# A chunked recurrence with B and K side by side: one product turns both, and GpSimd multiplies the factors' upper partitions

## The diff under test

K and B are no longer multiplied in place. Before the scaling they lie together in `raw` (unit, B or K, time); scaled, they go to `homes[n]`, where each chunk has 128 adjacent columns: on partitions 0 to 63 first B, then K, on partitions 64 to 127 first K, then B. As the order differs between the halves of the partitions, each half is written by an instruction of its own. VectorE writes the lower half (64 partitions, both factors, 1536 columns); GpSimd the upper half for units 0 to 5 (1536 columns), and only one factor of it (768 columns) for units 6 and 7, where VectorE takes the other. In `keys` one product with 64 by 128 weights replaces the two with 64 by 64. In chunks 1 to 3 its moving operand is the identity with A beside it, so that K times A comes out of it: `own_keys` and `take_ka` fall away for these chunks, VectorE masks in four half-size pieces a chunk (`take_ka_beside`), and `from_v` moves from beside the inverse's product to the end of the iteration. Chunk 0 starts without a state: its product with S, the clearing of S and the first addition to it are left out.

```diff
+    def decayed(eng, n, half, x, done):
+        rows = slice(64 * half, 64 * half + 64)
+        count = x.stop - x.start
+        by = chunks(e_inv[n % 2][rows]).rearrange("p (x c) t -> p x c t", x=1).broadcast_to([64, count, N_CHUNK, CHUNK])
+        to = homes[n][rows].rearrange("p (c x t) -> p x c t", x=2, t=CHUNK)
+        eng.tensor_tensor(to[:, ::-1][:, x] if half else to[:, x], raw[rows, n, x].rearrange("p x (c t) -> p x c t", t=CHUNK), by, MUL).then_inc(done, 1)
...
+            pool.wait_ge(s["kd"], 8)
+            pool.wait_ge(s["both"], KC)
+            pool.wait_ge(s["kk_a"], 8)
+            for n in range(8):
+                pool.wait_ge(s["e_inv"], n + 1)
+                if n:
+                    pool.wait_ge(s["kb_high"], n)
+                if n == 7:
+                    pool.wait_ge(s["k_high"], 1)
+                decayed(pool, n, 1, slice(0, 2 if n < 6 else 1), s["kb_high"])
             scan.gpsimd(pool, s)
...
-                    act.wait_ge(s["b_done"], n - 1)
+                    act.wait_ge(s["kb_low"], n - 1)
+                    act.wait_ge(s["kb_high"], n - 1)
...
-                dve.tensor_tensor(K[:, d, ct], K[:, d, ct], e_inv[n % 2], MUL).then_inc(s["k_done"], 1)
-                dve.tensor_tensor(B[:, d, ct], B[:, d, ct], e_inv[n % 2], MUL).then_inc(s["b_done"], 1)
+                if n:
+                    dve.wait_ge(s["kb_low"], n)
+                if n < 6:
+                    decayed(dve, n, 0, slice(0, 2), s["kb_low"])
+                else:
+                    decayed(dve, n, 0, slice(0, 2), s["kb_low"])
+                    dve.wait_ge(s["kb_high"], n)
+                    if n == 7:
+                        dve.wait_ge(s["k_high"], 1)
+                    decayed(dve, n, 1, slice(1, 2), s["k_high"])
...
-            n = 128 if p >= N_CTX else 64
+            n = 128 if p else 64
             for q in range(4 * i, 4 * i + 4):
                 for h in range(2):
                     bank, at = k.bank[1 + 2 * i + h], 128 * (q % 4)
-                    columns = eye_and(h, r_at + SEQ * q + 64 * latent(p)) if p >= N_CTX else eye[heads[h]]
-                    pe.matmul(bank[heads[h], at:at + n], piece(B, q, h, p), columns, start=True, stop=True, skip_group_check=True)
-                    last = pe.matmul(bank[heads[1 - h], at:at + n], piece(K, q, h, p), columns, start=True, stop=True,
+                    beside = r_at + SEQ * q + 64 * latent(p) if p >= N_CTX else a_at + time_of(q, p)
+                    last = pe.matmul(bank[:, at:at + n], k_and_b(q, h, p), eye_and(h, beside) if p else eye[heads[h]], start=True, stop=True,
                                      skip_group_check=True)
...
-        own_keys(1)
...
-            for q, h in both:
+            for q, h in both if p else ():
                 last = pe.matmul(GU[heads[1 - h], col(q)], piece(A, q, h, p), S[heads[h], q], start=False, stop=True,
...
-                if more:
+                if more and p + 1 >= N_CTX:
                     from_v(p + 1, q, h)
...
-            if p + 2 < N_CHUNK:
+            if N_CTX <= p + 2 < N_CHUNK:
                 own_keys(p + 2, ahead)
             elif ahead:
                 whole_inverse(ahead, GL)
+            if p + 1 < N_CTX:
+                pe.wait_ge(s["ka"], ka_taken(p + 1))
+                for q, h in both:
+                    from_v(p + 1, q, h)
...
+        def take_ka_beside(p, i):
+            dve.wait_ge(s["kb"], 2 * p + i + 1)
+            dve.wait_ge(s["mv_mm"], p)
+            for h in range(2):
+                rows = heads[1 - h]
+                dve.tensor_tensor(Mka[rows, 4 * i:4 * i + 4], half(i, 1)[rows, 4 * h:4 * h + 4], over(k.c("scan_a", 0, 64)[rows], 4),
+                                  MUL).then_inc(s["ka"], 1)
...
-        dve.memset(S, 0.0).then_inc(s["s"], 1)
...
-        take_ka(1)
```

More of the change, by code:

```diff
@@ L1002, in scan_part @@
     V = work[:, 0:6144].rearrange("p (d n c) -> p d n c", d=2, n=N_CHUNK)
-    nb_d, xb_d, nb_p, xb_p = (work[:, 6144 + 1024 * i:6144 + 1024 * (i + 1)] for i in range(4))
-    S, tmp_p = pair(work[:, 10240:10752], 8), work[:, 10752:11008]
+    nb_d, S = apart[:, 0:1024], pair(apart[:, 1024:1536], 8)
+    xb_d, nb_p, xb_p = (work[:, 7680 + 1024 * i:7680 + 1024 * (i + 1)] for i in range(3))
+    tmp_p = work[:, 10752:11008]
     two = lambda x: x.rearrange("p (h q c) -> p h q c", h=2, q=8)
@@ L1010, in scan_part @@
     UV = [two(nb_d), two(xb_d)]
-    vr = [x[:, 768 * i:768 * i + 768] for x in (before_y, work[:, 8192:10240]) for i in range(2)]
+    vr = [x[:, 768 * i:768 * i + 768] for x in (before_y, work[:, 8704:10240]) for i in range(2)]
     n_dram = nc.dram_tensor("scan_lower", [N_CHUNK, 32, 1024], F32, kind="Internal").ap()
@@ L1149, in lower @@
             for q, h in pieces:
-                last = pe.matmul(bank[heads[1 - h], col(q)], piece(A, q, h, c), piece(B, q, h, c), start=True, stop=True,
+                last = pe.matmul(bank[heads[1 - h], col(q)], piece(A, q, h, c), kept(q, h, c, 0), start=True, stop=True,
                                  skip_group_check=True)
@@ L1187, in own_keys @@
             for q, h in both:
-                last = pe.matmul(G1[heads[1 - h], col(q)], piece(K, q, h, p), piece(A, q, h, p), start=True, stop=True,
+                last = pe.matmul(G1[heads[1 - h], col(q)], kept(q, h, p, 1), piece(A, q, h, p), start=True, stop=True,
                                  skip_group_check=True)
@@ L1270, in tensor @@
         pe.wait_ge(first["a_done"], 6)
-        pe.wait_ge(first["b_done"], 6)
+        pe.wait_ge(first["kb_low"], 6)
+        pe.wait_ge(first["kb_high"], 6)
         pe.wait_ge(first["bonus"], KC - 1)
@@ L1280, in tensor @@
             pe.wait_ge(first["a_done"], n + 1)
-            pe.wait_ge(first["b_done"], n + 1)
+            pe.wait_ge(first["kb_low"], n + 1)
+            pe.wait_ge(first["kb_high"], n + 1)
             for c in range(4):
@@ L1284, in tensor @@
         pe.wait_ge(first["r_done"], 8)
-        pe.wait_ge(first["k_done"], 8)
+        pe.wait_ge(first["k_high"], 2)
         pe.wait_ge(first["fourier"], KC)
@@ L1408, in scalar @@
         act.wait_ge(first["r_done"], 8)
-        act.wait_ge(first["k_done"], 8)
+        act.wait_ge(first["k_high"], 2)
         for ct in range(KC):
@@ L1525, in vector @@
             more = p + 1 < N_CHUNK
-            dve.wait_ge(s["z_mm"], p + 1)
+            dve.wait_ge(s["z_mm" if p else "mv_mm"], max(p, 1))
             dve.tensor_copy(Z[heads[1]], eight(GU[heads[1], :])).then_inc(s["z1"], 1)
@@ L1532, in vector @@
                 take_mr(p + 1, 0)
+            elif more:
+                take_ka_beside(p + 1, 0)
             if more:
@@ L2900, in block_one @@
     lora, w0 = k.at(32512, 1024), k.at(21504, 2 * CH)
-    A, R, K, B = four(0, ALL), four(6144, SEQ), four(10240, ALL), four(16384, ALL)
+    A, R = four(0, ALL), four(6144, SEQ)
+    raw = k.at(10240, 8 * 2 * ALL).rearrange("p (n x t) -> p n x t", n=8, x=2)
+    unit_homes = [k.free_at + at for at in (36352, *range(10240, 20992, 2 * ALL))]
+    home_of = lambda q: unit_homes[2 * (q % 4) + q // 4]
     bonus_v, Y, kk = three(25600, 4, SEQ), three(27648, 4, SEQ), three(25600, 4, ALL)
```

75 lines of the change are left out of this document (45 added, 30 removed).

## The program it belongs to

```python
def step(s, inp):
    r_t, k_t, v_t, kk_t, a_t, w_t = inp
    sa = jnp.einsum("dbhij,dbhj->dbhi", s, kk_t)
    s = (s * w_t[..., None, :] - sa[..., :, None] * (kk_t * a_t)[..., None, :]
         + v_t[..., :, None] * k_t[..., None, :])
    y = jnp.einsum("dbhij,dbhj->dbhi", s, r_t) if readout else None
    return s, y
```

## The kernel as it stood

| | |
|---|---|
| median of 3 runs | 1879.55 us (1877.82 to 1880.42) |
| the profiled execution's own time | 1880.86 us |
| its span in the profile | 1879.1 us |
| TensorE busy | 1723.2 us (92%), 12442 MATMUL records |
| VectorE busy | 960.1 us (51%) |
| ScalarE busy | 512.5 us (27%) |
| GpSimd busy | 395.1 us (21%) |
| mean granted TensorE clock | 0.97 of full speed |

### Its profile

The page is one execution under the profiler, slowest core; times in us unless marked ns, Lnnn a source line. Parts: engine busy times, 40 slices in busy tenths (PEclk is TensorE's granted clock), DMA queues, the critical chain, the costliest instruction groups (busy, mean ns, idle before and its releaser), DMA issues. The chain is left out here.

```text
span 1879.1 us, 29991 instructions
## 1 busy us (share of the span) xinstructions
PE 1723.2 (92%) x12442; PEld 1153.9 (61%) x12442; DVE 960.1 (51%) x1631; ACT 512.5 (27%) x973; POOL 395.1 (21%) x404
## 2 busy tenths in 40 slices
PE   7999988789899999999999999899989988988877
PEld 3554487777788888788888888654453323333322
DVE  2675885557388888923588898543050001000113
ACT  4222543341355444310311121540131110110101
POOL 0000017610488887500111111100000000000000
PEclk9999999999999999999999999899999989899989
DMA  9553034204332222231585422303489999999996
GB/s 360 179 199 137 13 92 102 57 7 177 137 133 90 90 90 90 85 114 72 199 310 187 120 77 89 116 24 135 206 324 418 426 426 426 426 426 425 427 426 251
DMA packets 80395, 380.03 MB, mean 202 GB/s; under 512 B 34326, under 2 KB 37398, under 8 KB 54528
## 3 DMA queue, kind: packets, MB, share of 16 engines
q1 hardware_dynamic: 70000, 350.03, 48.1%
q0 software_dynamic: 6960, 26.66, 3.8%
q10 hardware_dynamic: 3296, 1.38, 0.3%
HBM read 363.57 MB, written 19.92 MB: 204 GB/s over the span
## 5 line engine op out<-in xcount | busy, mean ns | idle before, releaser
L4030 PE MATMUL psum<-mem 128*64 128x512 f32 x1504 | 357.4, 631 | 30.1 <-DMA mem<-in_w_upe 11.2
L2100 PE MATMUL psum<-mem 128*128 128x256 f32 x1232 | 267.5, 379 | 4.6 <-ACT mem L378 3.5
L4030 PEld LDWEIGHTS psum<-mem 128*64 128x64 f32 x1504 | 116.1, 145 | 250.2 <-issue 243.6
L2100 PEld LDWEIGHTS psum<-mem 128*128 128x128 f32 x1232 | 232.3, 189 | 39.8 <-ACT mem L378 4.3
L3066 PE MATMUL psum<-mem 128*128 128x256 f32 x896 | 196.9, 381 | 3.7 <-DVE mem L3247 3.2
L3066 PEld LDWEIGHTS psum<-mem 128*128 128x128 f32 x896 | 170.0, 190 | 30.5 <-issue 5.7
L2210 DVE SCALAR_TENSOR_TENSOR psum<-mem,psum 128x512 f32<-128x512 f32 x220 | 150.2, 746 | 0.0
L1681 PE MATMUL psum<-mem 128*128 128x256 f32 x594 | 133.3, 385 | 4.0 <-POOL mem L1663 1.8
L1681 PEld LDWEIGHTS psum<-mem 128*128 128x128 f32 x594 | 113.3, 192 | 22.9 <-issue 4.0
L4105 DVE TENSOR_TENSOR mem<-mem,psum 128x512 f32<-128x512 f32 x16 | 11.0, 688 | 222.5 <-issue 222.5
L2057 POOL TENSOR_TENSOR mem<-mem 128x512 f32<-128x512 f32 x88 | 111.6, 1281 | 54.9 <-ACT mem L2080 54.9
(11 more groups left out here) (466 smaller groups left out, 2589.7 us busy)
## 6 DMA issues: line engine op xcount, KB each, us to landing
mem<-in_w_upe SPq DMA_DIRECT2D x30, 2048.0 KB, 24.7
mem<-in_w_gate SPq DMA_DIRECT2D x29, 2048.0 KB, 28.3
mem<-in_w_downe SPq DMA_DIRECT2D x27, 2048.0 KB, 28.8
mem<-in_ada SPq DMA_DIRECT2D x32, 1024.0 KB, 6.7
mem<-in_w_up SPq DMA_DIRECT2D x22, 1024.0 KB, 4.8
mem<-in_ada POOLq DMA_DIRECT2D x16, 1024.0 KB, 7.2
mem<-in_w_in_g SPq DMA_DIRECT2D x12, 1024.0 KB, 5.1
mem<-in_w_down SPq DMA_DIRECT2D x16, 704.0 KB, 4.2
```

The costliest lines, as they stand in the source:

```text
L2100: ins = pe.matmul(bank, w[:, i], rhs[:, i], start=first and i == 0, stop=last and i == self.N - 1, skip_group_check=True)
L4030: last = pe.matmul(bank[halves[h], :], xs[:, kt, halves[h]], pair[h][0][:, kt, cols], start=kt == 0, stop=kt == tiles - 1, skip_group_chec ...
```

## A guess before measuring

VectorE was taken to bound the factor loop; TensorE's hand-written order, by columns and instruction count, the recurrence's chunks. Profiled 1880.86 - 4 - 2 - 1.5 + 20.5 + 0.5 = 1894.4, against the median 1893; range 1876 to 1903.

## Timing with the edit

The kernel now needs 0.82% more time.

The changed kernel takes **1894.67 us** (median of 5 runs, 1891.97 to 1899.38), the kernel before 1880.42 (median of 5, 1877.82 to 1881.48): ratio 1.0082, 95% interval 1.007 to 1.0094. The change makes it slower by 14.3 us; 1893 was forecast, in a range of 1876 to 1903.

The account below looks back on a forecast made before the run.

Parts of the forecast that it names:

- part 4, the factors' loop: Loop making the factors: GpSimd's instructions lie between VectorE's, so it lasts 52.2 us instead of 31.7, +20.5 us.
- part 4, TensorE's clock behind it: After the slower factor loop: TensorE may fall to 1.2 GHz and delay its first products, +0.5 us.
- part 3: Start of the recurrence: transposes no longer wait for `own_keys(1)`, and empty-state work falls away, -1.5 us.
- part 2: Context chunks 1 to 3: fewer matmul records against `from_v` alone and wider `keys`, -2 us, bounds -6 to +3.
- part 1: Latent chunks: fewer turning products, 256 matmul records or two of 22 instruction fetches less, -4 us, bounds 0 to 7.8.
- Rival 1: Factor units: the engines do not take turns, as instructions touch different partitions; +1.3 instead of +20.5, 1873 us, chance 0.13.
- Rival 2: Factor loop: turns, but GpSimd takes half the time on half the partitions; 11.9 replaces 23.8, 1881 us, chance 0.06.
- They take turns, one whole instruction each: VectorE and GpSimd at SBUF, read from a later stage: VectorE's 3.08 us alone become 5.46 and 5.65 beside GpSimd.
- Rival 3: Turns, nothing gained from context chunks, and TensorE's slow clock reaches the chain (+3): 1902 us, chance 0.07.
- 1.8 us three times: Context chunks: cost of `from_v` alone and wider `keys`, 1.8 us in each of three chunks, entered as +3.
- half a fetch or 2 us: Context chunks: saving from removing 64 of 288 matmul records a chunk, 2 us.
- I take half: Latent chunks: -4 us chosen between nothing and 7.8 (two fetch periods), as only part of each period is stall.

Follow-up runs that it names:

- e1: Changed kernel with VectorE multiplying both halves of partitions in the factor loop and GpSimd none: 1890.9 us, ratio 1.0053.
- e8: Changed kernel with GpSimd's multiplications in the factor loop replaced by fills with zero, upper-half factors left out: 1880.0 us, one run.
- e3: Changed kernel with GpSimd's multiplications in the factor loop replaced by copies, the decay of those factors left out: 1956.6 us, ratio 1.042.
- e5: Changed kernel with B and K in the same order in both halves, one VectorE instruction a unit, no GpSimd, wide products kept: 1872.0 us, ratio 0.9948.
- e7: e5 with the context chunks as before the change: 1874.8 us, ratio 0.9965.
- e6: e5 with the latent chunks' turning products split in two of 64 by 64 weights: 1882.2 us, ratio 1.0.
- e10: e5 with GpSimd's two additions of 128 x 1020 in the recurrence cut into four each: 1873.6 us, ratio 0.9961.
- e4: Changed kernel with each wide turning product of the latent chunks split in two of 64 by 64 weights: 1908.2 us, ratio 1.0147.
- e9: e5 with 32 waits on a semaphore long reached behind each turning phase of the latent chunks: 1883.3 us, ratio 1.0013.
- e2: Changed kernel with one VectorE instruction a unit and no GpSimd, first half turned by one wide product, second by two small: 1949.3 us, ratio 1.0383.

## Review

### Why the prediction was right, and where its steps missed

The forecast of 13.5 us more over the profiled execution met 13.8. The main term was right, in size and mechanism; that the sum met as well is luck, as four smaller terms were off, 3.3 us together in the kernel's favour, and 3.5 us in later stages, which were not in the forecast, made up for it. Against the profiled executions:

| term | forecast | measured |
|---|---|---|
| part 4, the factors' loop | +20.5 | +20.5 |
| part 4, TensorE's clock behind it | +0.5 | +1.0 |
| part 3, the start | -1.5 | -1.0 |
| part 2, context chunks | -2 | -0.5 |
| part 1, latent chunks | -4 | -9.8 |
| later stages | 0 | +3.5 |

**The factors (right, and shown).** The loop is 52.2 us long (216.44 to 268.65), the number forecast. Inside it two parts were off and made up for one another: GpSimd's turns held VectorE for 22.2 us (six times 3.2, once 1.6, once 1.2, from the lengths above those of the free instructions), not 23.8, and `bonus` lay outside the turns with all its 2.7 us, not 1.2. That it is turns is shown by e1 (GpSimd out: nothing held, 9.2 us less with more work for VectorE) and e8 (GpSimd writes only: nothing held). Rival 1 falls with the 4.19 us of A on 128 partitions beside an instruction on 64, and with the 3.03 us of e3 on partitions that GpSimd didn't touch. Rival 2 falls with GpSimd's lengths: 64 partitions by 1536 columns took 3.2 us and more, not 1.7. "They take turns, one whole instruction each" was right for VectorE's waits; GpSimd waited for up to three of VectorE's, which cost nothing here. Rival 3's sum has two slips, 3 us for "1.8 us three times" (5.4) and no -1.5 for part 3; without them it is 1903 instead of 1902.

**The clock behind the loop (mis-sized by 0.5).** In the first 5 us behind the loop the granted clock was 0.61 in the changed kernel, and the masks that wait for the Fourier part stand 47.5 us behind the loop's end instead of 46.4. In e1 they stand 53.5 us behind it (257.71 to 311.18). TensorE was busy for 36 of the loop's 53 us in the changed kernel, at a granted 0.81; before it was busy for 29 of 32.5 us at 1.00.

**The start (nearly right).** From the masks to chunk 1's copy of Z 14.7 us passed instead of 15.7. It isn't a sure gain: the same stretch took 16.7 in e5, where TensorE ran at 1.2 GHz in chunk 0 until 304 (granted 0.50 and 0.53, against 0.50 and 0.62 before).

**The context chunks (mis-sized).** -0.5 us for three chunks, not -2, and e7 gives 0.4. Between the Z copies of chunks 1 and 4 the "issue" stalls did go, from 4.0 us to none, and TensorE's idle time fell from 4.9 to 1.2; but its busy time rose from 21.6 to 24.8 us, both at full clock, by what was added there, and ate most of it. The term that was mis-sized is the balance of the two, which "half a fetch or 2 us" a chunk set too high. Parts 2 and 3 together were forecast at -3.5; e6, which has only them, measures as the kernel before, with an interval of 2.7 us to either side, which leaves room for the -1.5 of the two profiles and hardly for -3.5.

**The latent chunks (right mechanism, size too small by more than half).** The step that failed is "I take half" between nothing and two whole periods of 3.9 us. The forecast's count was exact (two fetches, 19 to 17 in the window), and what went was as long as two whole periods: TensorE's idle time fell by 7.5 us in the profiles of before and after and by 8.1 in e5 against e6. The reason given for taking half, that only a part of each period is a stall, doesn't bear on it: not two stalls went, but nearly all (eleven of over 0.25 us before, two after). The pattern holds in every profile: the seven kernels with 17 fetches between the Z copies of chunks 4 and 11 (after, e1, e3, e5, e7, e8, e10) took 66.0 to 72.8 us there, with 1.2 to 5.5 us of "issue", the three with 19 (before, e4, e6) 76.5 to 77.8, with 10.9 to 11.3. The remaining 2.3 us is a stretch at 1.2 GHz that stood behind the two longest stalls of before. In medians the part is worth 10.2 us (e5, e6) and, loosely, 13.5 (changed kernel, e4). The rule of the Trainium skill, "Runtime: NRT & Kernel Launch", section "Instruction fetch mechanics", that crossing a 16 KiB boundary is mostly hidden, does not hold in these chunks: by it e4 and e6 would cost nothing. That supply and not the array is what costs is read from the equal length of the turning phases and from stalls that in before, e4 and e6 all end 2.2 to 2.9 us behind the start of a fetch; e9, made to show it by itself, did not, and it rules out that the number of instructions is enough.

**Later stages (not in the forecast).** The changed kernel lies 10.2 us behind at 940 us and 14.3 at 1020, in code the change doesn't touch, where 1 MB loads land in 8.1 us (median) instead of 7.4. In e1, e4 to e7, e9 and e10 the same stretch cost 1.1 to 4.2 us against the profile before, and 5.7 in e8. Whether that one profile was lucky there, or the earlier layout helps these loads, stays open.

### What to carry to other kernels

Work given to GpSimd beside VectorE is no help where it reads SBUF and VectorE's instructions have both inputs there: it is put in between, whole instructions long, and on 64 partitions as on 128; VectorE doing both halves itself was faster. Look first for a layout in which the work doesn't double: here the price of the wide product could be paid by where three copies write, at no instruction more. And where the profile shows "issue" stalls on TensorE at an even pace of fetches, count instructions in the dense phases: here two fetches less in 78 us gave back 7.5 to 8.1 us, and one wide product for two small ones was worth that at no fewer columns. In the context chunks the same stalls went too, but there the columns were added to and the gain was gone.

### What was not expected of the hardware

- Alternating 64 x 128 and 64 x 64 weights made a phase of the same columns take 3.25 us instead of 1.16 (e2).
- A wait on a semaphore long reached cost about 23 ns on TensorE in a row of 32 (0.7 to 0.8 us), seen in twelve of fourteen blocks (e9).
- VectorE on partitions 0 to 63 was held for 1.29 us by a GpSimd copy on partitions 64 to 127 (e3).
- VectorE and ScalarE write to other partitions than they read at the same speed: 0.68 and 0.63 us for 64 x 512 in e5, 0.69 and 0.63 in the changed kernel.
- A GpSimd copy of 64 x 1536 took 1.54 us where no VectorE instruction stood in its way, a fill 1.40, and a multiplication held VectorE for 3.2; the copy holds it too, the fill does not.
- A stall of TensorE of 1.6 to 2.3 us ended 1.8 to 3.5 us ahead of GpSimd's first addition, whose four loads of 256 KB landed about then, in before, after, e5, e6 and e7; in e1, e9 and e10 the stall there was 0.5 to 1.1 us. Whether such loads delay the fetches was not tried.
